# Token tiles that cross the stage boundaries of a three-layer block in parts

**Trace summary.** The page is one execution under the profiler, slowest core; times in us unless marked ns, Lnnn a source line. Parts: engine busy times, 40 slices in busy tenths (PEclk is TensorE's granted clock), DMA queues, the critical chain, the costliest instruction groups (busy, mean ns, idle before and its releaser), DMA issues.

```text
span 1860.8 us, 16741 instructions
## 1 busy us (share of the span) xinstructions
PE 1703.6 (92%) x6670; PEld 908.8 (49%) x6670; DVE 719.4 (39%) x1292; ACT 251.4 (14%) x588; POOL 114.0 (6%) x121
## 2 busy tenths in 40 slices
PE   6999999899999999998898999997986675999997
PEld 1445556355554444445564886444744643333332
DVE  0654453557775001023373563012368633111112
ACT  1112113020000000001171110001201311110110
POOL 0000001100000000001000000002022101010001
PEclk9999999999999999999999999998998686999999
DMA  9452150225555322125303687433522127999996
GB/s 348 168 213 91 59 179 26 89 95 200 206 201 205 112 91 91 45 91 220 136 1 113 229 320 276 170 136 79 181 91 92 56 97 282 391 388 390 391 390 253
DMA packets 160685, 334.46 MB, mean 180 GB/s; under 512 B 15192, under 2 KB 15472, under 8 KB 160608
## 3 DMA queue, kind: packets, MB, share of 16 engines
q1 hardware_dynamic: 141408, 298.87, 44.4%
q0 software_dynamic: 18288, 31.37, 5.2%
q10 hardware_dynamic: 912, 3.17, 0.4%
HBM read 355.58 MB, written 15.48 MB: 199 GB/s over the span
## 4 chain that ended last, share of the span: by engine, by line
PE 84%; DVE 9%; DMA 2%; issue 2%; POOL 1%; ACT 1%; SPq 0%; DVEq 0%; ACTq 0%; POOLq 0%
PE psum L570 80%; PE psum L574 4%; POOL small L1329 1%; DMA wring<-in_w_mod 1%; DMA wring<-in_ev_w_in 1%; ACT wide L1460 1%; DVE big L2039 0%; DVE big L1813 0%; DVE small L1880 0%; ACT big L1460 0%; DVE xres L1887 0%; DVE big L2206 0%; DVE big L2225 0%; DVE small L2224 0%; DVE wide L2276 0%
## 5 line engine op out<-in xcount | busy, mean ns | idle before, releaser
L570 PE MATMUL psum<-wring,big 128*128 128x512 f32 (+1 forms) x1536 | 563.4, 603 | 13.5 <-issue 10.2
L570 PE MATMUL psum<-wide,wring 128*128 128x256 f32 (+3 forms) x1648 | 516.5, 478 | 3.5 <-DVE wide L1851 3.5
L570 PEld LDWEIGHTS psum<-wring,big 128*128 128x128 f32 (+1 forms) x1536 | 232.2, 174 | 327.8 <-issue 327.0
L570 PEld LDWEIGHTS psum<-wide,wring 128*128 128x128 f32 (+2 forms) x1648 | 269.2, 182 | 134.3 <-issue 109.0
L570 PE MATMUL psum<-wring,wide 128*128 128x512 f32 (+2 forms) x512 | 210.9, 561 | 3.4 <-DMA wring<-in_ev_w_in 3.4
L1813 DVE SCALAR_TENSOR_TENSOR wide<-wring,csilu,wide 128x512 f32<-128x512 f32 x252 | 175.5, 748 | 3.0
L1865 DVE TENSOR_TENSOR wide<-psum,gate 128x512 f32<-128x512 f32 x28 | 19.4, 691 | 356.7 <-PE psum L570 356.5
L1460 ACT ACTIVATE big<-psum 128x512 f32<-128x512 f32 (+1 forms) x153 | 79.9, 534 | 450.2 <-PE psum L570 394.4
L570 PEld LDWEIGHTS psum<-wring,wide 128*128 128x128 f32 x512 | 92.8, 193 | 89.2 <-issue 83.0
L1329 POOL TENSOR_TENSOR small<-small 128x1 f32<-128x1 f32 (+2 forms) x30 | 40.0, 1334 | 1117.6 <-DVE small L1882 926.6
L570 PE MATMUL psum<-big,wide 128*64 128x512 f32 (+1 forms) x408 | 91.7, 569 | 0.0
(11 more groups left out here) (257 smaller groups left out, 1058.5 us busy)
## 6 DMA issues: line engine op xcount, KB each, us to landing
wring<-in_mlp_w SPq DMA_DIRECT2D x32, 2048.0 KB, 8.8
wring<-in_w SPq DMA_DIRECT2D x32, 2048.0 KB, 20.8
wring<-in_w_mod SPq DMA_DIRECT2D x24, 2048.0 KB, 11.9
big<-in_w SPq DMA_DIRECT2D x23, 2048.0 KB, 20.8
wide<-in_w SPq DMA_DIRECT2D x14, 2048.0 KB
wring<-in_w_ada SPq DMA_DIRECT2D x12, 2048.0 KB, 9.2
wring<-in_w_in SPq DMA_DIRECT2D x8, 2048.0 KB, 8.3
wring<-in_ev_w_in SPq DMA_DIRECT2D x6, 2048.0 KB, 13.1
```

The lines of the kernel that those rows point to most:

```text
L570: return nc.tensor.matmul(o, a, b, start=first, stop=last)
```

**Timings so far.**

| what | value |
|---|---|
| median time of three runs (lowest, highest) | 1859.06 us (1856.77, 1860.87) |
| the profiled execution's own time, its span | 1862.66 us, 1860.8 us |
| TensorE (PE) busy | 1703.6 us, 92% |
| VectorE (DVE) busy | 719.4 us, 39% |
| ScalarE (ACT) busy | 251.4 us, 14% |
| GpSimd (POOL) busy | 114.0 us, 6% |
| chain that ended last, share of PE, of DVE | 84%, 9% |
| moved from and to HBM over the span | 199 GB/s |

**Computes.**

```python
def sublayer_residual(x, y, gate, g, b):
    return layer_norm(DEEPNORM_ALPHA * x + gate * y, g, b)

def sq_relu_mlp(h, w1, w2):
    return jnp.square(jax.nn.relu(h @ w1)) @ w2

for i in range(DEPTH):          # 2: scan mixer, then window attention
    ...
    h = x * (1.0 + sc1) + sh1
    ...
    x = sublayer_residual(x, y, g1, ln_g[i, 0], ln_b[i, 0])
    x = sublayer_residual(x, sq_relu_mlp(x * (1.0 + sc2) + sh2, mlp_w1[i], mlp_w2[i]), g2, ln_g[i, 1], ln_b[i, 1])
    if not last:
        xc = ...                # the same for the context tokens
# third layer
h = _rms(x, norm1_g[l]) * (1.0 + sc1[:, None, :]) + sh1[:, None, :]
z = h @ w_in[l]
...                             # scan and sparse attention, output projection, 16 experts
```

**Change tried.** The token tiles cross each boundary in two parts. At the first MLP and at the attention the parts are the context tiles and the `x` tiles; at the second MLP and the third layer they are tile 2 and tile 3. Each part is transposed, modulated and put through a first projection by itself: chunk 0 of the MLP (`lead`), keys and values of the attention (`keys1`, `tokens`), two matrices of the third layer (`token_part`). The last half of the second MLP matrix runs tile by tile; in the second layer the last tile's products come in two halves of 256 columns (`last_products`). Transposes of the first part stand in TensorE's list before the last tile's work. On VectorE the modulations and the norms change places accordingly, the squares of chunk 0 come as `square_lead` ahead of `squares`, and a small norm of the third layer (`t28`) moves ahead of the decay columns. On ScalarE the list follows the same order. The diff, cut to its core:

```diff
-W_IN_FIRST = (0, 3, 1, 8, 7)
+W_IN_LEAD = (8, 3)
+W_IN_FIRST = (8, 3, 0, 1, 7)
...
+        PARTS = {"mlp0c": (0, 1, 1, 0, 2, 2), "mlp0x": (0, 1, 0, T, 2, 2), "mix1c": (1, 0, 1, 0, 2, 3), "mix1x": (1, 0, 0, T, 2, 3),
+                 "mlp1a": (1, 1, 0, 0, 1, 3), "mlp1b": (1, 1, 0, P, 1, 3), "mix2a": (2, 0, 0, 0, 1, 4), "mix2b": (2, 0, 0, P, 1, 4),
+                 "moe": (2, 1, 0, 0, 2, 4)}
...
+        LEADS = {"0c": (0, T, 2), "0x": (T, 2 * T, 2), "1a": (0, P, 4), "1b": (P, 2 * P, 4)}
...
-            def out_project(l, y, tiles):
+            def out_project(l, y, tiles, between=None):
...
+                        if c == 1 and between is not None:
+                            between()
...
+            def lead(part):
+
+                lo, hi, per = LEADS[part]
+                w = weights((f"up{part[0]}", 0))
+                for b in range(4 // per):
+                    o = claim(f"up{part}{b}")
+                    for j in range(per):
+                        f = b * per + j
+                        for k in range(KC):
+                            last = mm(o[:, j * (hi - lo):(j + 1) * (hi - lo)], w[:, k, f * P:(f + 1) * P], hT[:, k, lo:hi],
+                                      k == 0, k == KC - 1)
+                    last.then_inc(bank_full, 1)
+
+            def up_project(l, n):
+
+                release((f"up{l}", 0))
+                for c in range(1, 8):
                     w = weights((f"up{l}", c))
                     for f in range(4):
-                        features(f"up{l}{4 * c + f}", w, f, lo, lo + n, due(f"up{l}", c, f))
+                        features(f"up{l}{4 * c + f}", w, f, 0, n, due(f"up{l}", c, f))
                     release((f"up{l}", c))
-                for half in range(2):
-                    outs = [claim(f"down{l}{half}{t}") for t in tiles]
-                    for g in range(4):
-                        w = weights((f"down{l}", 4 * half + g))
-                        if half == 0 and g == 0:
-                            pe.wait_ge(*moved(f"up{l}31"))
-                        for i, t in enumerate(tiles):
-                            for c in range(KC):
-                                last = mm(outs[i], h1T[:, g * KC + c, i * P:(i + 1) * P], w[:, c, :],
-                                          g == 0 and c == 0, g == 3 and c == KC - 1)
-                            if g == 3:
-                                last.then_inc(bank_full, 1)
+
+            def down_products(l, half, o, t, i, g):
+
+                w = weights((f"down{l}", 4 * half + g))
+                for c in range(KC):
+                    last = mm(o, h1T[:, g * KC + c, i * P:(i + 1) * P], w[:, c, :], g == 0 and c == 0, g == 3 and c == KC - 1)
+                if g == 3:
+                    last.then_inc(bank_full, 1)
+                return last
+
+            def down_first(l, tiles):
+
+                pe.wait_ge(*moved(f"up{l}31"))
+                outs = [claim(f"down{l}0{t}") for t in tiles]
+                for g in range(4):
+                    for i, t in enumerate(tiles):
+                        last = down_products(l, 0, outs[i], t, i, g)
+                    if g < 3:
+                        last.then_inc(w_used, 1)
+                        release_on_use((f"down{l}", g))
+                release((f"down{l}", 3))
+
+            def last_products(h):
+
+                o = claim(f"down113{h}")
+                for g in range(4):
+                    w = weights(("down1", 4 + g))
+                    for c in range(KC):
+                        last = mm(o[:, 0:T], h1T[:, g * KC + c, P:2 * P], w[:, c, h * T:(h + 1) * T],
+                                  g == 0 and c == 0, g == 3 and c == KC - 1)
+                    if h == 1 and g < 3:
+                        last.then_inc(w_used, 1)
+                        release_on_use(("down1", 4 + g))
+                last.then_inc(bank_full, 1)
+                if h == 1:
+                    release(("down1", 7))
+
+            def down_second(l, tiles, i):
+
+                t = tiles[i]
+                o = claim(f"down{l}1{t}")
+                for g in range(4):
+                    last = down_products(l, 1, o, t, i, g)
+                    if i == len(tiles) - 1:
                         if g < 3:
                             last.then_inc(w_used, 1)
-                            release_on_use((f"down{l}", 4 * half + g))
-                    release((f"down{l}", 4 * half + 3))
+                            release_on_use((f"down{l}", 4 + g))
+                        else:
+                            release((f"down{l}", 4 + g))
...
+            pe.wait_ge(x_ready, 2)
+            turn_x("mlp0c", xres, (0, 1))
             out_project(0, yT, (NT - 1,))
+            wait_h("mlp0c")
+            lead("0c")
             pe.wait_ge(x_ready, 4)
-            turn_x("mlp0", xres, range(4))
+            turn_x("mlp0x", xres, (2, 3))
             gate_rows(0, 1)
-            wait_h("mlp0")
-            mlp(0, range(4))
-
-
+            wait_h("mlp0x")
+            lead("0x")
+            up_project(0, 2 * T)
+            down_first(0, range(NT))
+            for t in range(NT - 1):
+                down_second(0, range(NT), t)
+            pe.wait_ge(x_ready, 6)
+            turn_x("mix1c", xres, (0, 1))
+            down_second(0, range(NT), NT - 1)
+            wait_h("mix1c")
+            w = weights(("od_qkv", 2))
+
+            def keys1(name, lo):
+
+                o = claim(name)
+                for p in range(2):
+                    for k in range(KC):
+                        last = mm(o[:, p * T:(p + 1) * T], w[:, k, p * P:(p + 1) * P], hT[:, k, lo:lo + T], k == 0, k == KC - 1)
+                last.then_inc(bank_full, 1)
+
+            keys1("k1c", 0)
+            for t in range(2):
+                tokens(f"v1{t}", w, t, T, T)
             pe.wait_ge(x_ready, 8)
-            turn_x("mix1", xres, range(4))
+            turn_x("mix1x", xres, (2, 3))
             gate_rows(1, 0)
-            wait_h("mix1")
-            w = weights(("od_qkv", 2))
-            for p in range(2):
-                features(f"k1{p}", w, p, 0, 512)
-            for t in range(NT):
+            wait_h("mix1x")
+            keys1("k1x", T)
+            for t in range(2, NT):
                 tokens(f"v1{t}", w, t, T, T)
...
+            def turn_first():
+                pe.wait_ge(x_ready, 9)
+                turn_x("mlp1a", xres, (2,))
+
+            out_project(1, yT1, (3,), turn_first)
+            wait_h("mlp1a")
+            lead("1a")
             pe.wait_ge(x_ready, 10)
-            turn_x("mlp1", xres, (2, 3))
+            turn_x("mlp1b", xres, (3,))
             gate_rows(1, 1)
-            wait_h("mlp1")
-            mlp(1, (2, 3))
-
-
+            wait_h("mlp1b")
+            lead("1b")
+            up_project(1, T)
+            down_first(1, (2, 3))
+            down_second(1, (2, 3), 0)
+            last_products(0)
+            pe.wait_ge(xn_ready, 1)
+            turn_x("mix2a", xn, (0,))
+            last_products(1)
+            wait_h("mix2a")
+
+            def token_part(c, t):
+
+                tokens(f"t2{c}{t}", weights(("w_in", c)), t, 512 if c < 8 else 72)
+                if t == 1:
+                    release(("w_in", c))
+
+            for c in W_IN_LEAD:
+                token_part(c, 0)
             pe.wait_ge(xn_ready, 2)
-            turn_x("mix2", xn, (0, 1))
-            wait_h("mix2")
+            turn_x("mix2b", xn, (1,))
+            wait_h("mix2b")
+            for c in W_IN_LEAD:
+                token_part(c, 1)
...
+            def squares(l, n):
+
+                for j in range(2):
+                    sum_mods(f"up{l}", 0, j)
+                for i in range(4, 32):
                     name = f"up{l}{i}"
-                    dve.wait_ge(relu_ready, 32 * l + i + 1)
-                    h = h1T[:, i, 0:n]
-                    free(v_.tensor_tensor(h, h, bank(name)[:, 0:n], ALU.mult), name)
+                    square(name, h1T[:, i, 0:n], bank(name)[:, 0:n])
                     if i % 2 == 1:
                         sum_mods(f"up{l}", i // 4, i % 4 // 2)
                 finish_mod(l + 1, 0, 12)
...
-            for t in range(NT):
+            for t in range(NT - 1):
                 residual_norm(0, "out", t)
-            modulate("mlp0")
-            mlp(0, range(NT))
-
-
-            modulate("mix1")
+            modulate("mlp0c")
+            residual_norm(0, "out", NT - 1)
+            modulate("mlp0x")
+            square_lead("0c")
+            square_lead("0x")
+            squares(0, 2 * T)
+            residual(0, "down0", 0, range(NT))
+            for t in range(NT - 1):
+                residual_norm(0, "down", t)
+            modulate("mix1c")
+            residual_norm(0, "down", NT - 1)
+            modulate("mix1x")
...
-            for t in (2, 3):
-                residual_norm(1, "out", t)
-            modulate("mlp1")
-            mlp(1, (2, 3))
-
+            residual_norm(1, "out", 2)
```

(197 more changed lines are left out.)

**Effect.** Change in run time: -0.39%.

The changed kernel takes 1851.49 us (median of six runs, 1849.24 to 1854.53) against 1859.63 us of the kernel before (six runs, 1856.77 to 1860.87). The ratio is 0.9961 with a 95% interval from 0.9948 to 0.9973: faster by 8.1 us, with 5.0 to 9.7 us in the interval. The profiled execution took 1851.04 us, its span is 1849.2 us.

What follows compares the result with a forecast made beforehand. The prediction took TensorE, busy for 92% of the span, to bound the kernel, waiting at four stage boundaries. Its terms summed as 14 + 10 - 3 - 2 = 19 us off, to 1840 us, range 1828 to 1851 us.

Steps and rivals of the forecast that it cites:

- 14 us at the third layer: Second layer to third: first tile's norm runs under second tile's products, its projections fill most of the other; 14 us off.
- losses of 3 us and 2 us at the entries to the MLPs: Two MLP entries: gaps worth some 10 us and 8 us go, stops give back 13 us and 10 us.
- At the attention the last tile's products and the keys and values of the context cover the norm, and 10 us come off.: First layer's MLP to attention: norm covered, with slow transposes and slow clock behind the gap; 10 us off.
- TensorE stops 11 us and 6 us at chunk 1.: Chunk 1 of the MLPs: first product needs the modulation sum, now behind both leads' squares; stops of 11 us and 6 us.
- The stops and what hangs on them give back 13 us and 10 us.: Two MLPs: stops, clock lost after, a first-norm wait inside the output projection and 128-column products cost 13 us and 10 us.
- The gaps at the entries are worth 10 us and 8 us.: Two MLP entries: TensorE's norm gaps go, with the slow clock behind them; some 10 us and 8 us off.
- The way to the other side, 1865 us: Third layer: second-half weights kept longer, two matrices land late, about 10 us wait each, both sums stalling; 1865 us.
- Everything behind moves along.: Behind the third layer's boundary: expert stage and its loads start after the router and move along.

Runs made afterwards that it cites:

- two other kernels with the same order on ScalarE: The changed kernel with the first sum between the leads' squares, 1824.09 us; the changed kernel with both MLP entries put back whole, 1836.83 us.

**Why the prediction was wrong.**

Forecast was a gain of 19 us, 1840 us within 1828 to 1851 us; measured were 8.1 us and 1851.49 us, so the time lay just outside the range. The main cause of the small gain: the change put the sums for the modulation on VectorE behind the squares of chunk 0, so TensorE stopped for 11.78 us and 7.62 us at chunk 1 of the two MLPs and then ran at the low clock. With the first sum alone moved ahead again the kernel took 1824.1 us, 27.4 us less; with the sum alone moved back in the kernel before, that one took 25.7 us more. The prediction named this stop and counted it in; it failed in the size of two terms: 14 us at the third layer, where 10.6 us came, and losses of 3 us and 2 us at the entries to the MLPs, where 5.9 us and 3.8 us were lost.

- *At the attention the last tile's products and the keys and values of the context cover the norm, and 10 us come off.* Right: that stretch is 9.4 us shorter, and TensorE has no wait in it for the norm.
- *14 us come off at the third layer.* This single term was most off: 10.6 us came. The second tile's norm was covered, as forecast. The step that failed is what comes behind it: the forecast had no term for a wait for the second tile's modulation, nor for the clock lost behind it. A gate (a SiLU) with a table load of 1.28 us stood ahead of the modulation on ScalarE, TensorE waited 2.69 us, and behind that the granted clock was at 0.75 for 11 us. With the gate put behind the modulation and nothing else changed, that boundary took 4.1 us less in one run, a little more than the 3.4 us that were missing.
- *TensorE stops 11 us and 6 us at chunk 1.* Right for the first MLP (11.78 us), short by 1.6 us for the second (7.62 us): a relu and a square come between the last product of chunk 0 and the sum, 1.5 us in both MLPs, and the sum itself takes 6.0 us there. In the first MLP the sum takes 10.16 us by its rows, where the forecast read 10.05 us.
- *The stops and what hangs on them give back 13 us and 10 us.* Measured by moving the sums alone: 14.25 us and 11.07 us for stop and slow clock, that is 2.5 us and 3.5 us beyond the stops themselves. The forecast had counted in these terms a wait for the first norm and narrower products too; they stay when the sum is moved (in the second MLP 0.69 us of wait), so these terms were mis-sized by more than 1 us each.
- *The gaps at the entries are worth 10 us and 8 us.* With the first sum moved ahead and the stops gone, the two stretches were 8.4 us and 7.3 us shorter than before. So the entries lost 5.9 us and 3.8 us where 3 us and 2 us were forecast.
- *The way to the other side, 1865 us: weights that come late at the third layer, with two waits of about 10 us.* It didn't come to that: the wait for them is 0.75 us. Two such waits on top of the forecast would also give 1860 us and not 1865 us.
- *Everything behind moves along.* Right: from the third layer's scan to the end it takes 524.84 us before and 524.67 us after.

The traces put the effect of the change at 10.5 us (11.6 us less the 1.1 us that differ ahead of it), the medians at 8.1 us with an upper end of 9.7 us. Stretches that no edit touched differed by up to 3 us between the profiled executions, so I don't explain this remainder.

**What to carry to other kernels.**

Splitting work at a boundary moves more than the work: whatever rode along in the old order, here a sum in the shadow of chunk 0, needs a new place, and the place is found by asking for each product behind the split what it reads and when that is made. A wait that the profile calls "issue" has to be looked up in the program; here the end of the VectorE group that makes the sum, 410.78 us, and TensorE's start, 410.88 us, gave it away. Where an engine's list is rearranged around a critical short step, put slow neighbours such as a table load behind it: 1.88 us of gate work ahead of the modulation that TensorE waited for came with 2.7 to 4.5 us more at that boundary, in three traces against one. What this is worth in the time of the whole kernel is not shown: with the two exchanged it took 1848.11 us in a single run, against 1849.24 to 1854.53 us.

**What the runs showed of the hardware.**

A stop of TensorE cost more than its length here. After the stop of 11.78 us in the first MLP the granted clock was 0.56 of the full one from 411 to 416 us and 1.00 after that, and a pair of 512-column instructions took 2.05 us in place of 1.10 us: the levels of 1.2 and 2.4 GHz. Together with the stops it came to 14.25 us for 11.78 us and 11.07 us for 7.62 us, taken as what the stretch lost when the first sum was moved ahead and the stop went; with the first sum moved back in the kernel before, it was 14.3 us for 11.78 us and 10.6 us for 7.14 us. The Trainium skill, "TensorE: Matmul & The Clock Gate", section "What's actually happening", says that the low level is the default state and that activity releases it; the rows agree, 0.62 in the stop, 0.56 behind it, 1.00 later.

What I had not expected: behind the wait of 2.69 us in the third layer the clock was 0.75 over the next 11 us, and with the gate put behind the modulation, so that this wait was 1.58 us, and the same products around it, it stayed at 1.00. Between these two, 1.1 us of wait went with 4.1 us of time. The size differs from one execution to another: in two other kernels with the same order on ScalarE the waits were 2.69 us and 2.54 us, and the products behind them took 12.26 us and 10.61 us, against 11.90 us in the changed kernel and 8.89 us behind the wait of 1.58 us.
